# Modulation columns: TensorE matrix-vector products or VectorE dot products

## What was changed

The first 16 columns stay as they are. The other 56 come from loads of 0.5 MB in float32, one per column, issued by SyncE into two buffers of their own; each partition holds one row of the transposed weights. VectorE multiplies it with silu(c), which lies along the free dimension in every partition, and sums it in the same instruction. The row of c is loaded (0.5 MB, broadcast on the host) and put through Silu ahead of FFN1. The columns are spread over the units: nine with the units 5 to 12, then two with every three units from unit 22 on. The out-projection's matmuls now also wait for the gate's scale.

```diff
-    ada_d = din("w_ada", [36, 128, 2048])
+    ada_d = din("w_ada", [8, 128, 2048])
+    adat_d = din("w_adat", [56, 128, 1024])
+    crow_d = din("crow", [128, 1024])
...
+    ADS = [view(o_expb + 4096 * i, F32, (1024,)) for i in range(2)]
+    CCB = view(o_expb + 8192, BF16, (1024,))
+
+    def ada_dot(j, deps=()):
+        wt = ADS[j % 2]
+        S.op("sp", lambda e: e.dma_start(out=wt, in_=adat_d[j - 16]), writes=[wt], dma="d_ads%d" % (j % 2), nbytes=1 << 19,
+             deps=deps)
+        S.op("dve", lambda e: e.scalar_tensor_tensor(out=wt, in0=wt, scalar=1.0, in1=CCB, op0=ALU.mult, op1=ALU.mult,
+                                                     accum_out=MOD[:, j:j + 1]),
+             reads=[wt, CCB], writes=[wt, MOD[:, j:j + 1]], cost=1.22)
+
+    def ada_bias(lo, hi):
+        tt(MOD[:, lo:hi], MOD[:, lo:hi], CST[:, 8 + lo:8 + hi], ALU.add, [MOD[:, lo:hi], CST], [MOD[:, lo:hi]], 0.17)
...
+    S.op("sp", lambda e: e.dma_start(out=ADS[0], in_=crow_d), writes=[ADS[0]], dma="d_crow", nbytes=1 << 19,
+         deps=[ADA[7][1]])
+    act(CCB, ADS[0], AF.Silu, reads=[ADS[0]], writes=[CCB], cost=1.0, tset=SILU)
...
-        ada_next = [8] if first else [36]
+        ada_next = [16] if first else [72]
...
             n = ucount[0]
-            if ada_next[0] < 36 and n >= 9 and (ada_next[0] < 12 or n % 3 == 0):
-                c = ada_next[0]
-                ada_load(c, [uops[max(0, n - 7)]])
-                t = Tile()
-                ada_mm(c, t, c)
-                ada_out(t, c, 1)
-                ada_next[0] += 1
-                if ada_next[0] == 12:
-                    der(2)
-                if ada_next[0] == 36:
-                    for r in range(3, 9):
-                        der(r)
+            for _ in range(2 if first and n == 5 else 1):
+                j = ada_next[0]
+                if j < 72 and n >= 5 and (n <= 12 or (n > 20 and n % 3 != 0)):
+                    ada_dot(j, [uops[max(0, n - 4)]])
+                    ada_next[0] += 1
+                    if j == 23:
+                        ada_bias(16, 24)
+                        der(2)
+                    if j == 71:
+                        ada_bias(24, 72)
+                        for r in range(3, 9):
+                            der(r)
...
-                S.op("pe", mm, reads=[w for w in wos] + [ACTB[:, jl, b, :] for jl in range(nk)], writes=[t],
+                S.op("pe", mm, reads=[w for w in wos] + [ACTB[:, jl, b, :] for jl in range(nk)] + [DER[:, 3 * sub + 2, :]], writes=[t],
...
-        "w_ada": np.stack([_cols(w_ada, 256 * cc, 256) for cc in range(36)]),
+        "w_ada": np.stack([_cols(w_ada, 256 * cc, 256) for cc in range(8)]),
+        "w_adat": w_ada.T[2048:].reshape(56, 128, 1024),
...
+        m["crow"] = np.ascontiguousarray(np.broadcast_to(c[b], (128, D)))
```

## What the kernel has to compute

```python
cc = jax.nn.silu(c)                                   # (2, 1024)
mod = (cc @ w_ada[l] + b_ada[l]).reshape(b, 9, 1024)  # sh1 sc1 gt1 sh2 sc2 gt2 sh3 sc3 gt3
h = modulate(rms_norm(x, g_ffn1), sh1, sc1)           # h * (1 + scale) + shift
x = x + 0.5 * gt1 * swiglu(h, w_ffn1_in, w_ffn1_out)  # 1024 -> 2 x 2816 -> 1024
h = modulate(rms_norm(x, g_mix), sh2, sc2)
x = x + gt2 * token_mix(h, ...)
h = modulate(rms_norm(x, g_ffn2), sh3, sc3)
x = x + 0.5 * gt3 * swiglu(h, w_ffn2_in, w_ffn2_out)
```

## The kernel as it stood

| | us |
|---|---|
| time, median of 3 runs (1581.0 to 1584.09) | 1582.96 |
| the profiled execution's own time | 1581.47 |
| its span on the slowest core | 1579.6 |
| TensorE matmul busy (95% of the span) | 1494.0 |
| VectorE busy (51%) | 809.4 |
| ScalarE busy (29%) | 454.8 |
| GpSimd busy (5%) | 78.4 |

### Its profile

How to read it: one execution, slowest core, us unless ns; L and a number is a source line. 1 busy time by engine, 2 the same in 40 slices (tenths; PEclk the granted TensorE clock), 3 DMA queues, 4 the chain that set the end, 5 groups by cost and what they waited for, 6 DMA issues and landing times.

```text
span 1579.6 us, 23368 instructions; the slowest of 8 cores (1572.1 to 1579.6 us)
## 1 busy us (share of the span) xinstructions
PE 1494.0 (95%) x8372; PEld 707.3 (45%) x8372; DVE 809.4 (51%) x1315; ACT 454.8 (29%) x641; POOL 78.4 (5%) x152
## 2 busy tenths in 40 slices
PE   1597999999999999988999999999999999999998
PEld 1243444444444444454565444444444444444443
DVE  1353717245163556667875557745544616253644
ACT  2462010110101026548666444523511010101010
POOL 1001000000000000000000000001000000000000
PEclk7799999999999999999999999999999999999999
DMA  9946142531624201340024445336332131211022
GB/s 176 249 84 94 29 71 47 88 67 28 107 54 74 41 14 67 76 103 1 15 68 73 76 68 121 68 64 116 54 54 40 28 54 28 47 27 28 1 107 107
DMA packets 24302, 107.12 MB, mean 68 GB/s; under 512 B 2816, under 2 KB 3072, under 8 KB 21760
## 3 DMA queue, kind: packets, MB, share of 16 engines
q0 software_dynamic: 21312, 75.67, 28.7%
q1 hardware_dynamic: 2880, 29.98, 5.4%
HBM read 168.71 MB, written 12.58 MB: 115 GB/s over the span
## 4 chain that ended last, share of the span: by engine, by line
PE 88%; DMA 6%; DVE 2%; ACT 2%; issue 2%; POOL 0%; DVEq 0%; ACTq 0%; POOLq 0%
PE ps L663 42%; PE ps L693 21%; PE ps L1007 7%; PE ps L817 4%; PE ps L1020 3%; PE ps L1039 3%; DMA arena<-w1i 2%; PE ps L953 1%; DMA arena<-w_kqvu 1%; PE ps L800 1%; PE ps L577 1%; DMA arena<-w_ada 1%; DVE arena L496 1%; PE ps L899 1%; PE ps L863 1%
## 5 line engine op out<-in xcount | busy, mean ns | idle before, releaser
L663 PE MATMUL ps<-arena 128*128 128x512 bf16 x3152 | 690.7, 380 | 7.8 <-DMA arena<-w1i 4.9
L484 ACT ACTIVATE arena<-ps 128x512 bf16<-128x512 f32 (+3 forms) x426 | 268.0, 653 | 967.1 <-PE ps L663 800.7
L663 PEld LDWEIGHTS ps<-arena 128*128 128x128 bf16 x3152 | 306.7, 98 | 376.9 <-issue 12.1
L496 DVE SCALAR_TENSOR_TENSOR arena<-ps,arena 128x512 f32<-128x512 f32 (+1 forms) x500 | 359.5, 747 | 79.0 <-PE ps L693 20.4
L490 DVE TENSOR_TENSOR arena<-arena,ps 128x512 bf16<-128x512 bf16 x198 | 134.7, 686 | 501.0 <-PE ps L663 482.4
L693 PE MATMUL ps<-arena 128*128 128x512 bf16 x1584 | 346.7, 380 | 5.9 <-DMA arena<-w1o 3.8
L693 PEld LDWEIGHTS ps<-arena 128*128 128x128 bf16 x1584 | 155.1, 98 | 194.1 <-issue 11.9
L490 DVE TENSOR_TENSOR arena<-arena 128x1024 bf16<-128x1024 bf16 (+8 forms) x178 | 109.9, 637 | 33.6 <-ACT arena L484 27.6
L1007 PE MATMUL ps<-arena 128*128 128x512 bf16 x512 | 116.0, 379 | 0.0
L496 DVE SCALAR_TENSOR_TENSOR arena<-arena 128x512 f32<-128x512 f32 (+1 forms) x120 | 84.4, 739 | 31.5 <-ACT arena L484 22.2
L484 ACT ACTIVATE arena<-arena 128x512 f32<-128x512 f32 (+2 forms) x86 | 89.5, 1053 | 35.7 <-DVE arena L496 22.8
(11 more groups left out here) (60 smaller groups left out, 495.5 us busy)
## 6 DMA issues: line engine op xcount, KB each, us to landing
arena<-w_ada POOLq DMA_DIRECT2D x36, 512.0 KB, 8.9
arena<-w_gate POOLq DMA_DIRECT2D x24, 512.0 KB, 7.3
arena<-w1i POOLq DMA_DIRECT2D x22, 512.0 KB, 7.1
arena<-w3i POOLq DMA_DIRECT2D x22, 512.0 KB, 5.2
arena<-x SPq DMA_DIRECT2D x5, 2048.0 KB, 14.1
outT<-arena SPq DMA_DIRECT2D x8, 1024.0 KB, 3.9
arena<-w1o POOLq DMA_DIRECT2D x10, 512.0 KB, 6.7
arena<-w_kqvu POOLq DMA_DIRECT2D x10, 512.0 KB, 7.9
```

Of the source, the lines that this page charges most:

```text
L484: return e.activation(out=o, in_=i, func=func, scale=scale)
L496: return e.scalar_tensor_tensor(out=out, in0=in0() if callable(in0) else in0, scalar=scalar, in1=in1() if callable(in1) else in1, op0=op0, ...
L663: ins = e.matmul(pst(t), lhsT=w[:, kt, :], rhs=hk(b, kt), start=(kt == 0), stop=(kt == 7))
```

## A guess before measuring

The prediction took TensorE to bound the kernel in the first feed-forward stage. It summed 1583 - 9.5 - 7.8 + 3 + 2 = 1570.7 us, less a microsecond or two for a free slot, to 1569 us, range 1558 to 1581.

## On the chip

Run time stayed within half a per cent, up by 0.37%.

| | before | after |
|---|---|---|
| time, median, us | 1582.23 | 1588.64 |
| ratio to the kernel before | 1 | 1.0037, interval 1.0023 to 1.0051 |
| span of the profiled execution, slowest core, us | 1579.6 | 1586.6 |

The change made the kernel slower by 0.37%; 1569 us were predicted. The medians are over six runs of each, the three of before that were known at the prediction among them; ratios leave disturbed runs out.

What follows compares the result with a forecast made beforehand.

Steps and rivals of the forecast that it cites:

- the last term of the sum: End of FFN1: the ring leaves one more free slot for the mixer's weights, worth perhaps a microsecond or two.
- The chunks' removal: First feed-forward stage on TensorE: 28 column chunks of 0.38 us go, 10.6 us, counted as 9.5 us gained.
- The wait for w1o: Before the first out-projection: w1o gets slots free long before, so TensorE's idle time of about 7.8 us goes.
- The start: Early FFN1: costs of 3 us for nine dots on VectorE and 2 us for loading the row of c.
- the nine early dots: Units 5 to 12, where norms run and TensorE sometimes waits on VectorE: nine dot products cost 3 us.
- c's row: Loading the row of c adds 0.5 MB while the DMA engines are full: 2 us lost.
- The rival named in the prediction: Dot loads queue behind x on SyncE, VectorE blocks with norms behind it: some 17 us back, 1586 us; slower given 0.07.

## Looking back

### Why the prediction was wrong

The prediction was 1569 us, 0.9% faster; the kernel became 0.37% slower, 1588.64 against 1582.23 us.

- **The main cause is the shift of the weight ring, outside the code that was changed.** FFN1 takes 42 loads through the ring of nine slots instead of 70, so its last weights lie one slot lower. The mixer, which follows FFN1, starts with the products for V, and the second of V's two weight tiles now falls into a slot that is read until the last out-projection. It is issued at 672.35 instead of 665.81 us, and the list scheduler answers with another order of the mixer. Kernel after against kernel before, the mixer loses 12.4 us: from 6.4 us ahead near the end of FFN1 to 6.0 us behind. With one slot of the ring skipped, and nothing else changed, the kernel takes 1569.04 us, 0.9940 of the kernel before. The kernel before with only the ring moved loses 12.9 us in the same stretch.
- **The step that failed** is the last term of the sum, that the ring "also ends FFN1 with one more free slot for the mixer's weights, worth perhaps a microsecond or two", a gain of 1.7 us on the way from 1570.7 to 1569. In its place the mixer lost 12.4 us. The count was right: of the mixer's six places three are free early instead of two. What matters is whose slot each load gets, and when that slot's last reader is done: the free place went to K, and V, which is needed first, got one that is read longest. The late weights and the new order cost about the same: with the good order and the late weights the kernel stands at 0.9998 of the kernel before, with early weights and the bad order at 1.0002, against 0.9940 with neither.
- **The late weights cost more than the wait.** With the good order forced, TensorE waits 9.42 us, its granted clock is 0.59 of full speed in that stretch of 10 us and 0.90 in the next, and 32 matmuls of V take 6.29 us instead of 3.66, near the lower of the two levels, 1.2 GHz. The Trainium skill, "TensorE: Matmul & The Clock Gate", section "HAM oscillation — how this bites in real kernels", describes this for a loop: a wait for a DMA lets the clock fall, and the next matmuls start cold. The trace agrees, for a single wait.
- **The chunks' removal** was put at 9.5 us, 0.38 us for each chunk of two columns that stood between blocks of matmuls. After the first group it gave 7.1 us (from 0.7 us behind at 205 us to 6.4 us ahead at 515 us) for the 20 chunks of that stretch, 0.36 us each. The mechanism was right, the size a little high.
- **The wait for w1o**, the first out-projection's weights, was put at 7.8 us. The loads moved from 138 and 141 to 26 and 29 us, and 9.2 us came back in this place (from 10.8 us behind to 1.6). Right.
- **The start was mis-sized**: 5 us were charged, 3 for the nine early dots and 2 for c's row, and the kernel after is 10.8 us behind before that gain. Of these 6.7 us are lost by 112 us and 3.6 us more in waits about the last block's norm. The dots' time on VectorE is not the reason: with the nine dots cut to an eighth of their length the kernel stays at 0.9941, as with the slot skipped alone. Nor are the weight loads that are newly early: held back, they leave it at 0.9947. In that run the last block of x has landed at 80.44 us, and ScalarE starts on that block's squares only at 115.91 us, behind the norm before it in its list; this points to the order once more, but no run changed it. C's row may be worth the 2 us charged: the fourth w1i tile is waited for 4.6 us instead of 2.4 (medians of the cores), and still 4.5 us with those early loads held back, when c's row and the first dot's load are what the change adds to the queues ahead of it. No run left c's row out, and how the rest divides stays open.
- **The rival named in the prediction**, that VectorE blocks on dot loads that land late and some 17 us come back, gave 1586 us, near the measured time. It happened in small. In the first group VectorE waits 0.8 to 3.8 us for such loads, and on four of the eight cores the first out-projection then waits 0.8 to 3.5 us for the gate's scale. Later in FFN1 VectorE sits idle much longer for them, 66.3 us in all on the slowest core, but TensorE waits only 3.6 us for VectorE there and gains 7.1 us on the kernel before all the same (median of the cores). The time was lost later, in the mixer, so that number was near by luck.

Sum of the kernel after against the kernel before, in us: 10.8 lost at the start, 9.2 and 0.9 back by 205 us with w1o, 7.1 gained by the chunks, 12.4 lost in the mixer: 10.8 - 10.1 - 7.1 + 12.4 = +6.0, which is the distance at the end of the trace.

### What to carry to other kernels

When a change takes loads out of a shared ring, work out the slot number of every later load that overlaps it, and who reads that slot last; a count of free slots doesn't tell when a load can start. In a kernel whose order comes from a scheduler at build time, a local change is also a new order elsewhere, so compare the order of the untouched stages first: here a single skipped slot turned 1.0037 of the time before into 0.9940. And before a gain is called disproved, split the span by progress of the engine that bounds it: here TensorE was 6.4 us ahead near the end of FFN1 while the total was worse.

### What the runs showed that was not expected

- The scheduled order of one stage, with the same work and its weights in place, is worth some 9 us in 180 us of mixer: with one slot skipped the kernel stands at 0.9940 of the kernel before, and at 1.0002 when the order of the kernel after is forced on it. TensorE loses it in waits of 0.2 to 1.3 us for ScalarE and VectorE, no one of which stands out in the page.
- A dot of 1024 elements takes 1.22 us and a reading of the accumulator 0.08 us behind it, 1.30 us in all, where two multiply-adds of 512 had suggested 1.4 us.
- Five weight tiles of 1 MB in HBM, issued at 26 to 39 us in a stretch where the DMA engines are fully busy (share 1.01), could be held back until 80 us without a change that shows: 0.9947 of the kernel before, and 0.9940 with them early.
